# Experts of rank 3 and 4 get 96 token slots, and the slots of eight weight sets are packed into five groups of 128 columns

## The diff under test

The experts of rank 3 and 4 (passes 2 and 3) get 96 slots instead of 128; ranks 1 and 2 keep 128, and the four light ones 64. Passes 2 and 3 then go by rounds of two quads, eight sets. In a round the slots of the eight sets, 4 x 96 + 4 x 64 = 640 columns, are laid end to end and cut into five groups of 128 columns. The hidden product of each group keeps tokens at rest and streams weights, with two or three pieces of 64 or 32 columns side by side (`PIECES`: set in the round, first token slot, width, first array column). So all five groups are transposed, one transpose a group, into 640 columns in SBUF (`act_cols`), from which the output products take each set's 96 or 64 columns. The output products stay one for each 96-slot set and one for each pair of light sets. The condition of the fallback is tightened to rank 3 having at most 96 tokens.

```diff
@@ -92,6 +92,32 @@
 CAP_L = P // 2
 QUADS = EXP_SETS // 2
 GCOL = CAP + CAP_L
+
+CAP_M = 96
+N_FULL = 2
+ROUNDS = QUADS // 2
+
+
+PIECES = [[(0, 0, 64, 0), (0, 64, 32, 64), (1, 0, 32, 96)],
+          [(1, 32, 64, 0), (2, CAP, 64, 64)],
+          [(3, CAP, 64, 0), (4, 0, 64, 64)],
+          [(4, 64, 32, 0), (5, 0, 32, 32), (5, 32, 64, 64)],
+          [(6, CAP, 64, 0), (7, CAP, 64, 64)]]
+FIRST_USE = [(0, 1), (2,), (3, 4), (5,), (6, 7)]
+COL_OF = [0, 96, 192, 256, 320, 416, 512, 576]
+LAST_PART = [0, 1, 1, 2, 3, 3, 4, 4]
+
+
+def parts_before(p, r=0):
+    return 3 * QUADS * N_FULL + 5 * (ROUNDS * (p - N_FULL) + r)
+
+
+def turns_before(p, r=0):
+    return QUADS * N_FULL + 5 * (ROUNDS * (p - N_FULL) + r)
+
+
+def cap_of(p):
+    return CAP if p < N_FULL else CAP_M
...
+        act_cols = scr[:, 4096:4736]
+        act_u, sg_u = ([b[:, 0, :], b[:, 1, :], c] for b, c in ((act_h, act_l), (sg_h, sg_l)))
...
@@ -866,7 +894,11 @@
 
                     pe.wait_ge(sems("pick_ready"), 4 * (p + 1))
                     for j, u in enumerate((0, 3, 1, 0)):
-                        if j == 2 and p:
+                        if j == 1 and p > N_FULL:
+                            pe.wait_ge(sems("turn_out"), turns_before(p - 1, ROUNDS - 1) + 4)
+                        if j == 2 and p > N_FULL:
+                            pe.wait_ge(sems("moe_act"), parts_before(p))
+                        elif j == 2 and p:
                             act_of(p - 1, QUADS - 1, 1)
                         if j == 3:
...
+                def hidden_packed(p, r, i):
+
+
+                    w = {}
+                    for s_, _, _, _ in PIECES[i]:
+                        n = set_at(p, 2 * r, s_)
+                        if s_ in FIRST_USE[i]:
+                            landed(pe, n)
+                        w[s_] = slot(n)[:, 0:2 * KD * P].rearrange("p (u k f) -> p u k f", u=2, k=KD)
+                    if i == 2 and r == 0:
+                        pe.wait_ge(sems("spread_out"), p)
+                    for k in range(KD):
+                        for s_, lo, width, row_ in PIECES[i]:
+                            last = mm(bank[i % 3][row_:row_ + width, 0:2 * P].rearrange("p (u f) -> p u f", u=2),
+                                      hg[:, k, lo:lo + width], w[s_][:, :, k, :], start=(k == 0), stop=(k == KD - 1))
+                    last.then_inc(sems("moe_hidden"), 1)
+
+                def turn_packed(p, r, i):
+
+                    pe.wait_ge(sems("moe_act"), parts_before(p, r) + i + 1)
+                    pe.wait_ge(sems("turn_out"), turns_before(p, r) + i)
+                    if i == 4 and r == ROUNDS - 1 and p < N_HEAVY - 1:
+                        pe.wait_ge(sems("gathered_act"), 4 * (p + 1) + 2)
+                    nc.tensor.transpose(bank[3][:, 0:P], act_u[i % 3], ident[:, :]).then_inc(sems("turn_full"), 1)
+
+                def output_packed(p, r, s_):
+
+                    n = set_at(p, 2 * r, s_)
+                    pe.wait_ge(sems("turn_out"), turns_before(p, r) + LAST_PART[s_] + 1)
+                    if r == 0 and s_ == 0:
+                        pe.wait_ge(sems("scatter_out"), 4 * p)
+                    for hh in range(2):
+                        last = mm(bank[4 + hh][0:CAP_M, :], act_cols[:, COL_OF[s_]:COL_OF[s_] + CAP_M],
+                                  slot(n)[:, 2 * KD * P + hh * 512:2 * KD * P + (hh + 1) * 512],
+                                  start=(r == 0 and s_ == 0), stop=(r == ROUNDS - 1 and s_ == 5))
+                    release(last, n)
+
+                def output_pair(p, r, s0):
+
+                    pe.wait_ge(sems("turn_out"), turns_before(p, r) + LAST_PART[s0 + 1] + 1)
+                    for hh in range(2):
+                        for i in range(2):
+                            n = set_at(p, 2 * r, s0 + i)
+                            last = mm(bank[6 + hh][i * CAP_L:(i + 1) * CAP_L, :],
+                                      act_cols[:, COL_OF[s0 + i]:COL_OF[s0 + i] + CAP_L],
+                                      slot(n)[:, 2 * KD * P + hh * 512:2 * KD * P + (hh + 1) * 512],
+                                      start=(r == 0 and s0 == 2), stop=(r == ROUNDS - 1 and s0 == 6))
+                            if hh:
+                                release(last, n)
...
-                                last = mm(bank[4 + 2 * t + hh][:, :], spread[:, u, t * P:(t + 1) * P],
-                                          yg[:, hh * 512:(hh + 1) * 512], start=(u == 0), stop=(u == 1))
+                                rows_ = slice(0, P if u else cap_of(p))
+                                last = mm(bank[4 + 2 * t + hh][:, :], spread[rows_, u, t * P:(t + 1) * P],
+                                          yg[rows_, hh * 512:(hh + 1) * 512], start=(u == 0), stop=(u == 1))
...
                 for p in range(N_HEAVY):
                     pe.wait_ge(sems("gathered_dve"), 4 * (p + 1))
                     pe.wait_ge(sems("gathered_act"), 4 * (p + 1))
-                    for q in range(QUADS):
+                    for r in range(ROUNDS if p >= N_FULL else 0):
+                        hidden_packed(p, r, 0)
+                        if r:
+                            output_pair(p, r - 1, 6)
+                        else:
+                            scatter(p - 1)
+                        hidden_packed(p, r, 1)
+                        turn_packed(p, r, 0)
+                        hidden_packed(p, r, 2)
+                        output_packed(p, r, 0)
+                        turn_packed(p, r, 1)
+                        hidden_packed(p, r, 3)
+                        turn_packed(p, r, 2)
+                        output_packed(p, r, 1)
+                        turn_packed(p, r, 3)
+                        output_pair(p, r, 2)
+                        hidden_packed(p, r, 4)
+                        if r == ROUNDS - 1 and p < N_HEAVY - 1:
+                            gather(p + 1)
+                        output_packed(p, r, 4)
+                        output_packed(p, r, 5)
+                        turn_packed(p, r, 4)
+                    for q in range(QUADS if p < N_FULL else 0):
                         hidden_heavy(p, q, 0)
                         if q:
                             output_light(p, q - 1)
@@ -996,7 +1101,10 @@
                         output_heavy(p, q, 1)
                         turn_light(p, q)
                     spread_turns(p)
-                    output_light(p, QUADS - 1)
+                    if p < N_FULL:
+                        output_light(p, QUADS - 1)
+                    else:
+                        output_pair(p, ROUNDS - 1, 6)
                 scatter(N_HEAVY - 1)
...
+                def act_packed(p, r, i):
+
+                    dve.wait_ge(sems("moe_silu"), parts_before(p, r) + i + 1)
+                    v.tensor_tensor(act_u[i % 3], sg_u[i % 3], bank[i % 3][:, P:2 * P], ALU.mult
+                                    ).then_inc(sems("moe_act"), 1)
+
+                def turned_packed(p, r, i):
+
+                    dve.wait_ge(sems("turn_full"), turns_before(p, r) + i + 1)
+                    v.tensor_copy(act_cols[:, i * P:(i + 1) * P], bank[3][:, 0:P]).then_inc(sems("turn_out"), 1)
...
+                g.done(v.scalar_tensor_tensor(out=most, in0=rank_top[:, N_FULL:N_FULL + 1], scalar=float(CAP - CAP_M),
+                                              in1=most, op0=ALU.add, op1=ALU.max))
...
-                g.done(v.tensor_scalar(room, room, float(CAP - CAP_L), CAP_L - 0.5, ALU.mult, ALU.add))
+                g.done(v.tensor_reduce(onehot, by_rank[:, 0:N_FULL, :].rearrange("p r e -> p e r"), AX, ALU.add))
+                g.done(v.tensor_tensor(room, room, onehot, ALU.add))
+                g.done(v.tensor_scalar(room, room, float(CAP_M - CAP_L), CAP_L - 0.5, ALU.mult, ALU.add))
...
-                    for q in range(QUADS):
+                    for r in range(ROUNDS if p >= N_FULL else 0):
+                        act_packed(p, r, 0)
+                        if r == 0:
+                            scattered(p - 1)
+                        act_packed(p, r, 1)
+                        turned_packed(p, r, 0)
+                        act_packed(p, r, 2)
+                        turned_packed(p, r, 1)
+                        if r == 1:
+                            wpicks(p)
+                            if p < N_HEAVY - 1:
+                                picks(p + 1)
+                        if p == N_HEAVY - 1 and 2 <= r < 6:
+                            early_update(r - 2)
+                        act_packed(p, r, 3)
+                        turned_packed(p, r, 2)
+                        turned_packed(p, r, 3)
+                        act_packed(p, r, 4)
+                        if r == ROUNDS - 1 and p < N_HEAVY - 1:
+                            gathered(p + 1)
+                        turned_packed(p, r, 4)
+                    for q in range(QUADS if p < N_FULL else 0):
...
```

(19 more changed lines are left out.)

## What the kernel has to compute

```python
def swiglu(x, w1, w3, w2):
    return (jax.nn.silu(x @ w1) * (x @ w3)) @ w2

def moe_swiglu(x, w_router, w1, w3, w2):
    bn, s, d = x.shape
    t = x.reshape(bn * s, d)
    logits = (t @ w_router).astype(jnp.float32)
    top_val, top_idx = lax.top_k(logits, TOP_K)
    top_w = jax.nn.softmax(top_val, axis=-1)
    combine = jnp.sum(jax.nn.one_hot(top_idx, N_EXPERTS, dtype=jnp.float32) * top_w[..., None], axis=1)
    out = jnp.zeros_like(t)
    for e in range(N_EXPERTS):
        out = out + combine[:, e:e + 1].astype(t.dtype) * swiglu(t, w1[e], w3[e], w2[e])
    return out.reshape(bn, s, d)
```

## Baseline

| what | value |
|---|---|
| time, median of 3 runs | 2494.78 us (2494.44 to 2497.01) |
| profiled execution, its own time | 2498.62 us |
| span of the profile | 2496.8 us |
| TensorE busy | 2355.4 us, 94% |
| VectorE busy | 687.3 us, 28% |
| ScalarE busy | 330.2 us, 13% |
| DMA queue of the weights | 577.73 MB, 58.3% of 16 engines |
| mean granted clock of TensorE | 0.97 |

### One profiled run, no edit

How to read it: one execution, slowest core, us unless ns; L and a number is a source line. 1 busy time by engine, 2 the same in 40 slices (tenths; PEclk the granted TensorE clock), 3 DMA queues, 4 the chain that set the end, 5 groups by cost and what they waited for, 6 DMA issues and landing times.

```text
span 2496.8 us, 31026 instructions
## 1 busy us (share of the span) xinstructions
PE 2355.4 (94%) x13042; PEld 1664.4 (67%) x13042; DVE 687.3 (28%) x1473; ACT 330.2 (13%) x855; POOL 10.0 (0%) x36
## 2 busy tenths in 40 slices
PE   2999999998899999999999999998999999589999
PEld 2776777785666666676676666556677766456776
DVE  5662133443200010001001110135522224662222
ACT  1311000311000000000000000110211120241111
POOL 0000000000000000000000000000000000000000
PEclk9989999998899999999999999988999999699999
DMA  9743577400899979997998899922044443103440
GB/s 408 280 155 135 205 306 305 184 27 9 342 390 379 378 306 377 381 377 313 380 378 355 328 387 382 381 99 104 1 155 153 155 169 127 76 1 152 152 151 17
DMA packets 55406, 584.24 MB, mean 234 GB/s; under 512 B 6256, under 2 KB 6640, under 8 KB 8432
## 3 DMA queue, kind: packets, MB, share of 16 engines
q1 hardware_dynamic: 53424, 577.73, 58.3%
q10 hardware_dynamic: 1856, 4.68, 0.5%
HBM read 581.34 MB, written 1.05 MB: 233 GB/s over the span
## 4 chain that ended last, share of the span: by engine, by line
PE 89%; DVE 8%; ACT 1%; issue 1%; DMA 1%; SPq 0%; DVEq 0%; ACTq 0%
PE bank L769 18%; PE bank L887 17%; PE bank L783 9%; PE bank L898 8%; PE bank L914 8%; PE bank L583 7%; PE bank L605 5%; PE bank L931 4%; PE bank L741 4%; PE bank L556 1%; PE bank L566 1%; PE bank L876 1%; PE bank L954 1%; DMA ring<-in_stream 1%; DVE proj L1394 1%
## 5 line engine op out<-in xcount | busy, mean ns | idle before, releaser
L769 PE MATMUL bank<-h_t,ring 128*128 128x256 f32 x2112 | 468.1, 380 | 2.5 <-DVE h_t L1358 1.7
L769 PEld LDWEIGHTS bank<-h_t,ring 128*128 128x128 f32 x2112 | 402.2, 191 | 83.6 <-issue 28.7
L887 PEld LDWEIGHTS bank<-scr,ring 128*128 128x128 f32 x3584 | 410.6, 192 | 63.8 <-issue 63.8
L887 PE MATMUL bank<-scr,ring 128*128 128x128 f32 x3584 | 425.6, 277 | 2.4 <-issue 2.4
L1731 DVE TENSOR_TENSOR scr<-bank,scr 128x128 f32<-128x128 f32 x168 | 48.9, 291 | 765.6 <-ACT scr L2351 765.6
L783 PE MATMUL bank<-ring,proj 128*128 128x512 f32 x528 | 237.4, 592 | 0.2
L898 PE MATMUL bank<-ring,scr 128*128 128x512 f32 x448 | 216.2, 605 | 0.0
L914 PE MATMUL bank<-ring,scr 128*64 128x256 f32 x1792 | 205.7, 382 | 0.0
L914 PEld LDWEIGHTS bank<-ring,scr 128*64 128x64 f32 x1792 | 123.7, 137 | 99.1 <-issue 42.5
L1585 DVE SCALAR_TENSOR_TENSOR proj<-bank,cols,proj 128x254 f32<-128x254 f32 (+1 forms) x176 | 76.7, 477 | 347.2 <-ACT proj L2330 342.6
L783 PEld LDWEIGHTS bank<-ring,proj 128*128 128x128 f32 x528 | 100.2, 190 | 100.3 <-issue 94.9
(11 more groups left out here) (414 smaller groups left out, 1507.1 us busy)
## 6 DMA issues: line engine op xcount, KB each, us to landing
ring<-in_stream SPq DMA_DIRECT2D x366, 1536.0 KB, 8.1
gate<-in_b_ada ACTq DMA_DIRECT2D x3, 512.0 KB, 10.2
x<-in_x ACTq DMA_DIRECT2D x1, 1024.0 KB, 12.0
out<-x SPq DMA_DIRECT2D x4, 256.0 KB, 2.0
cols<-in_cols SPq DMA_DIRECT2D x1, 965.5 KB, 6.3
ws<-in_sgu_w ACTq DMA_DIRECT2D x2, 256.0 KB, 7.0
proj<-in_b_ada ACTq DMA_DIRECT2D x1, 512.0 KB, 4.2
gate<-in_final_g ACTq DMA_DIRECT2D x1, 512.0 KB, 3.7
```

What stands on the lines that cost most here:

```text
L769: last = mm(b[:, u * T:(u + 1) * T], w[:, u, k, :], h_t[:, k, :], start=(k == 0), stop=(k == KD - 1))
L887: last = mm(bank[i][:, u * CAP:(u + 1) * CAP], w[:, u, k, :], hg[:, k, 0:CAP], start=(k == 0), stop=(k == KD - 1))
```

## Forecast, written ahead of the run

The weight stream was to bound most rounds at 31.5 to 32 us, with TensorE's 29.7 after each change of experts; 2 x (3.4 + 6 x 1.4), about 24 us saved, gave 2472 us, range 2450 to 2497.

## Measured

The edit cost 4.8% of the run time.

The changed kernel takes 2617.28 us (median of 4 runs, 2610.33 to 2621.26) against 2495.9 us before: a ratio of 1.048, 95% interval 1.0452 to 1.0507. The forecast was 2472 us. The profiled execution took 2610.33 us, with a span of 2608.6 us and a mean granted clock of 0.975.

A forecast was written before the change was run, and what follows sets the result against it.

The forecast's parts named there:

- a round at 29.7 us: TensorE in passes 2 and 3: 29.7 us for two quads, 3.4 less than 33.1, 48 us in all.
- five groups of 3.6: Hidden products of a round: five instead of six, each eight steps of 256 moving columns, about 18.2 us together.
- outputs of 11.0 in all: Output products of a round on TensorE: they stay at 11.0 us.
- five transposes: Transposes of a round on TensorE: five of them add about 0.5 us.
- the fallback loop stays out: Loop over all sets: would cost far more, but only if the third expert had over 96 tokens.
- pieces of 64, 32 and 32 columns stream together: Hidden products of three pieces: the TensorE saving holds only if these pieces stream at the same time.
- more than two can: Array overlap: 64 instructions on small blocks take 1.18 us, so more than two pieces can stream at once.
- The way to the other side: Three-piece products: no overlap beyond two, 5.4 us each, near 2512 us; one after another, about 2545; slower overall 0.13.
- starved rounds: Rounds bound by the weight stream in passes 2 and 3: about 31.5 to 32 us each.
- a net gain of 24 us: Passes 2 and 3 together: 2 x (3.4 + 6 x 1.4), about 24 us saved.
- the first round of a pass is not starved: Round after each change of experts: ring filled behind gather and scatter, so it can run at TensorE's 29.7 us.
- uneven releases: Seven weight slots: set 4 wanted early, two sets let go together, raising a round from 31.1 to 31.5 to 32 us.

## Review

### Why the prediction was wrong

The prediction was 2472 us, 0.9% faster; the kernel took 2617.28 us, 4.8% slower.

**The main cause.** In the changed kernel products that use different numbers of array columns, 64 and 32, never streamed at the same time. A mixed group, with one 64-column and two 32-column pieces, takes 9.1 us where the prediction had 3.6, and there are 28 such groups (two a round, 14 rounds): 28 x 5.44 = 152 us. With the 64 cut into two 32s, and nothing else changed, the group took 3.66 us and the kernel 2505.8 us instead of 2617.3. With one 64 and one 32 alone it still took 9.07, and with the widths sorted, so that the width changes once in a group, 7.25. So about 3.6 us of the surplus are streams that run one after the other, and 1.8 are the changes of width.

**The sum of what was measured.** With every group of one width and half of each weight set loaded, so that the weights were always in time, the two changed passes fell by 49.8 us, to 433.6. The mixed groups add 152, and waits for landings 15.7 (twelve, of up to 1.8 us): 49.8 off and 168 on, about 118 us. The two passes together went from 483.4 to 602.1 us, 118.7 more.

**Right: what TensorE has to do with groups of one width.** The prediction put a round at 29.7 us by five groups of 3.6, outputs of 11.0 in all and five transposes. With half of each weight set loaded, so that nothing had to be waited for, a round took 29.5 us: 17.9 for the five groups (forecast 18.2), 10.6 for the outputs (11.0) and 1.0 for the five transposes (0.5). The transposes cost twice what was said and the rest a little less, so that the sum came out nearer than its terms. That the fallback loop stays out was right as well: the timeline goes from the gather straight into pass 0, and holds none of its products.

**Wrong: that pieces of 64, 32 and 32 columns stream together.** This was named as the condition of the whole forecast, and two rows were read for it: two products of 64 columns in 3.67 us for 32 instructions, and 64 instructions on blocks of 32 rows by 32 columns in 1.18 us. Both rows show products of one width, side by side. Neither shows two widths, and "more than two can" was carried from the one case to the other. The forms in the rows (128*64, 32*32) said so. The way to the other side was named but sized too small: 5.4 us a group and 2512 us if no more than two streams overlap, and 2545 us if they ran one after another. The second figure does not follow from its words: at 0.22 us for each of 48 instructions three streams in turn would take about 10.6 us a group. It fits some 7.2 us, the 64 first and then the two 32s together, which is the order that the trace shows. That order cost 9.1, since each change of width costs a further 0.13 us or so, and each mixed group has 15 of them.

The Trainium skill, TensorE: Matmul & The Clock Gate, in the part on packing small matmuls by row and column tiling, says that products in different column groups run at the same time, and gives 2.38 times the speed for three of 32 columns. This trace agrees for equal widths: four of 32 took 3.66 us where two of 64 took 3.62. The 64 beside the 32 did not run at the same time here: 9.07 us for the two. The page TensorEngine Tiling (Array Packing) of the Trainium skill, under When to Use Tiling, counts two tiles for 64 columns and four for 32; both of those show here, each by itself.

**Wrong in size: what the stream of weights takes back.** The prediction had starved rounds, in which TensorE waits for weights, of 31.5 to 32 us and a net gain of 24 us. In the changed kernel this never came to bear, since TensorE itself needed some 40 us a round. It shows with the mixed groups cut into 32s: rounds of 33.5 us (1231.29 to 1264.76), the two passes at 494.1 us, 10.7 more than before, the kernel at 1.0036 times the time of before. That the first round of a pass is not starved was right: in both passes the first wait came with the second round. Against 433.6 us with half-size transfers, the stream cost 60.5 us: 38.3 of waits for landings, and about 22 because the granted clock fell to 1.2 GHz behind many of them (mean 0.95 and 0.96 over the two passes, 1.00 in the steady stage before). The forecast had allowed 24 (48 less 24) for waits and nothing for the clock. It is not the bandwidth alone: over one starved round of that kernel the DMA share was 0.92 at 372 GB/s, with two gaps in which slices fell to 4 tenths and less, where the prediction had taken 405 GB/s and added 0.4 to 0.9 us for uneven releases. The trace shows what the gaps are: ahead of them SyncE had issued no transfer for 8.6 and 5.3 us, as it waited for TensorE to release a set. No run changed the order of the releases, so how the 38.3 us divide between that order and the bandwidth stays open.

### What to carry to other kernels

When products share the array side by side, give all pieces of a group one width, even where that takes more instructions: four pieces of 32 took 3.66 us, a 64 and two 32s 9.1. Evidence for overlap holds for the very shapes that the rows show; read the form in each row before it is used for another. And before work is taken from TensorE where the DMA share is already 0.94, work out which slot each transfer waits for: a gain of 50 us on TensorE came out as a loss of 11 in those passes, half-clock stretches included.

### What the runs showed of the hardware

- A product of 64 columns and one of 32, both on all 128 rows and in float32, never overlapped, on either side of the array: 64 first at column 0 with 32s at 64 and 96, or 32s at 0 and 32 with the 64 at 64, 9.1 us both. Pieces of one width overlapped fully: two of 64 in 3.62 us, four of 32 in 3.66, each with 256 moving columns and eight steps.
- Each change of width costs about 0.13 us: (9.1 - 7.25) / 14, with one change left of 15 in a group. At a change the load of the next piece starts only with its first product, 0.31 us behind the last start of the other width.
- In the kernel with all pieces of 32 columns in the mixed groups, 11 of 14 waits of 1.9 to 3.3 us were followed by a stretch at half the granted clock, 1.2 GHz, and the next group took 5.2 to 6.6 us instead of 3.66. The length of the wait did not decide it: behind one of 1.89 us the group took 5.36 us, behind one of 2.00 us 3.66. In the changed kernel none of the twelve waits, of up to 1.8 us, was followed by a slower group.
